# Input in batches of two tiles, with the low-rank projections in between

**Trace summary.** One profiled execution on the slowest core, in us unless ns is written; L12 is line 12 of the kernel. 1 busy time (PEld: TensorE's weight loads), 2 busy tenths in 40 slices (PEclk: granted clock), 3 DMA queues, 4 the chain that ended last, 5 costly groups with the idle time before them and its releaser, 6 DMA issues.

```text
span 609.6 us, 8904 instructions; the slowest of 8 cores (604.3 to 609.6 us)
## 1 busy us (share of the span) xinstructions
PE 531.5 (87%) x2966; PEld 388.6 (64%) x2966; DVE 306.4 (50%) x781; ACT 149.3 (24%) x342; POOL 81.0 (13%) x81
## 2 busy tenths in 40 slices
PE   0689999989997889879799988978988699999994
PEld 0588666658785778767677877857874244444461
DVE  5724332299796776655676785598433500000003
ACT  2721322232441412223332321321121110000001
POOL 1000000010151620240212330231000000000000
PEclk9879999999997999999999999999998799999999
DMA  7929411114104000052000000000207999999700
GB/s 243 323 71 282 154 36 35 34 52 139 37 1 160 31 2 1 1 152 109 1 2 1 2 2 2 1 1 2 91 15 240 314 329 311 333 316 325 243 1 34
DMA packets 25739, 67.49 MB, mean 111 GB/s; under 512 B 1808, under 2 KB 4240, under 8 KB 25568
## 3 DMA queue, kind: packets, MB, share of 16 engines
q1 hardware_dynamic: 25696, 66.92, 34.0%
HBM read 66.39 MB, written 0.52 MB: 110 GB/s over the span
## 4 chain that ended last, share of the span: by engine, by line
PE 73%; DVE 14%; issue 6%; ACT 4%; DMA 1%; DVEq 1%; POOL 0%; ACTq 0%; SPq 0%; POOLq 0%
PE psum L1290 19%; PE psum L1599 13%; PE psum L1417 12%; PE psum L1585 6%; PE psum L1425 4%; DVE arena L1127 3%; PE psum L1354 2%; PE psum L1329 2%; PE psum L1539 2%; DVE stats L805 2%; PE psum L1440 1%; PE psum L1341 1%; PE psum L1401 1%; PE psum L1267 1%; PE psum L1252 1%
## 5 line engine op out<-in xcount | busy, mean ns | idle before, releaser
L1290 PE MATMUL psum<-arena 128*128 128x130 f32 (+3 forms) x624 | 133.6, 376 | 1.3 <-DVE arena L853 1.3
L1417 PE MATMUL psum<-arena 128*128 128x128 f32 (+1 forms) x864 | 110.3, 278 | 24.0 <-DVE arena L1127 13.2
L1417 PEld LDWEIGHTS psum<-arena 128*128 128x128 f32 (+1 forms) x864 | 100.6, 189 | 37.0 <-issue 34.8
L1290 PEld LDWEIGHTS psum<-arena 128*128 128x128 f32 x624 | 99.8, 194 | 33.5 <-issue 1.4
L1599 PE MATMUL psum<-arena 128*128 128x512 f32 (+1 forms) x192 | 80.0, 573 | 1.7 <-DVE arena L1212 1.7
L551 POOL TENSOR_TENSOR arena<-arena,consts 128x512 f32<-128x512 f32 x45 | 57.1, 1272 | 180.8 <-PE psum L1417 123.1
L1599 PEld LDWEIGHTS psum<-arena 128*128 128x128 f32 x192 | 37.1, 196 | 40.6 <-issue 39.9
L1127 DVE STREAM_TRANSPOSE arena<-arena 32x128 f32<-32x128 f32 x180 | 54.5, 303 | 6.9 <-DVE arena L1065 0.5
L1222 DVE TENSOR_TENSOR arena<-psum,arena 128x512 f32<-128x512 f32 (+1 forms) x6 | 3.9, 647 | 102.7 <-PE psum L1599 102.7
L1585 PE MATMUL psum<-arena 128*128 128x512 f32 x88 | 38.8, 593 | 0.8 <-ACT arena L781 0.8
L642 ACT ACTIVATE arena<-psum 128x130 f32<-128x130 f32 (+3 forms) x39 | 13.1, 375 | 101.6 <-PE psum L1290 101.6
(11 more groups left out here) (244 smaller groups left out, 610.6 us busy)
## 6 DMA issues: line engine op xcount, KB each, us to landing
arena<-in_w_in SPq DMA_DIRECT2D x25, 512.0 KB, 5.1
arena<-in_w_down SPq DMA_DIRECT2D x22, 512.0 KB, 15.3
arena<-in_w_gate SPq DMA_DIRECT2D x5, 2048.0 KB, 21.5
arena<-in_w_up SPq DMA_DIRECT2D x5, 2048.0 KB, 25.4
arena<-in_x SPq DMA_DIRECT2D x8, 512.0 KB, 9.7
arena<-in_w_out SPq DMA_DIRECT2D x8, 512.0 KB, 8.3
arena<-in_rows SPq DMA_DIRECT2D x6, 512.0 KB, 15.5
arena<-in_lora SPq DMA_DIRECT2D x9, 256.0 KB, 7.5
```

Of the source, the lines that this page charges most:

```text
L1290: mm = pe.matmul(psum[:, 3 * (n % 2) + g, 0:cols], w_ring[n % RING][:, k, :], hT[:, k, first:first + cols], start=(k == 0), stop=(k == KT ...
L1417: mm = pe.matmul(b[0:cols, width * h:width * h + width], left(h), right(h), start=True, stop=True)
```

**Starting point.**

| what | value |
|---|---|
| median of 3 runs | 609.93 us (609.12 to 611.61) |
| profiled execution, its own time | 611.15 us |
| its span, slowest core | 609.6 us (cores 604.3 to 609.6) |
| PE busy / weight loads | 531.5 us (87%) / 388.6 us |
| DVE / ACT / POOL busy | 306.4 / 149.3 / 81.0 us |
| PE on the chain that ended last | 73% of the span |
| mean granted clock, cores 0 to 7 | 0.964 to 0.975 |

**Task.**

```python
h = layer_norm(x, ln_in_g, ln_in_b)
for l in range(DEPTH):
    p = h @ w_in[l]
    p_rw, p_na, p_mla = jnp.split(p, [RW_IN, RW_IN + NA_IN], -1)
    o_rw = rwkv7_mixer(p_rw, ...)
    o_na = neighbourhood_attention(p_na, rpb)
    o_mla = mla_attention(p_mla, ...)
    mix = jnp.concatenate([o_rw, o_na, o_mla], -1) @ w_out[l]
    h = layer_norm(DN_ALPHA * h + mix, ln1_g[l], ln1_b[l])
    ff = (jax.nn.silu(h @ w_ffn_gate[l]) * (h @ w_ffn_up[l])) @ w_ffn_down[l]
    h = layer_norm(DN_ALPHA * h + ff, ln2_g[l], ln2_b[l])
```

**Change tried.** The transposes go in five batches (tiles 0 and 1, 2 and 3, 4 and 5, 6 and 7, and 8). A batch takes four banks, each holding two channel groups of 256 columns; the banks rotate over six, and the other two take LK0 to LB. TensorE's order becomes: batches 0 and 1, LK0, batch 2, LK1, LK2, batch 3, LK3, LK4, batch 4, and then the rest as before. ScalarE evicts most batches, between square roots, odd tiles and the copies of LK0 to LK2; VectorE evicts two pairs of batch 3, and batch 4. GpSimd masks the halo of each slot by itself. The parameters and the first three weight tiles are loaded between the tiles of x. LK0 to LB now use banks 6 and 7 in turn.

```diff
--- before.py
+++ after.py
@@ -276,6 +276,17 @@
         eps_ready = signal("eps_ready")
         normed, sd_ready, turned = signal("normed"), signal("sd_ready"), signal("turned")
         h_turned, h_odd, h_masked, x_unit = signal("h_turned"), signal("h_odd"), signal("h_masked"), signal("x_unit")
+        BATCHES = [(0, 1), (2, 3), (4, 5), (6, 7), (8,)]
+        LAST_BATCH = len(BATCHES) - 1
+        BATCH_OF_SLOT = [0, 1, 1, 2, 2, 3, 3, 4]
+        TURN_BY_DVE = ((3, 1), (3, 3))
+        def turn_bank(batch, pair):
+            return (4 * batch + pair) % 6
+        def tile_bank(n, g):
+            return 6 + n % 2 if n <= SLOTS else 3 * (n % 2) + g
...
@@ -424,12 +435,18 @@
         def _(sp):
             sp.dma_start(x_ring[0], a["x"][0]).then_inc(x_in[0], 16)
             sp.dma_start(ident, a["consts"][:, 0:P]).then_inc(ident_in, 16)
+            def load_weights(n):
+                sp.dma_start(w_ring[n % RING], a["w_in"][n].rearrange("p (k m) -> p k m", k=KT)).then_inc(w_in[n % RING], 16)
             for t in range(1, 8):
                 sp.dma_start(x_ring[t], a["x"][t]).then_inc(x_in[t], 16)
+                if t == 1:
+                    sp.dma_start(par[:, :], a["par"]).then_inc(par_in, 16)
+                if 4 <= t < 7:
+                    load_weights(t - 4)
             sp.dma_start(x_ring[8][0:LAST], a["x"][8, 0:LAST]).then_inc(x_in[8], 16)
-            sp.dma_start(par[:, :], a["par"]).then_inc(par_in, 16)
-            for s in range(RING):
-                sp.dma_start(w_ring[s], a["w_in"][s].rearrange("p (k m) -> p k m", k=KT)).then_inc(w_in[s], 16)
+            for n in range(3, RING):
+                load_weights(n)
...
@@ -506,6 +523,17 @@
             for eps, value in ((eps_ln, LN_EPS), (eps_rms, RMS_EPS), (eps_gn, GN_EPS)):
                 pool.memset(eps, value).then_inc(*eps_ready.mark(value))
+            def mask_halos(s):
+                pool.wait_ge(*h_turned.at(BATCH_OF_SLOT[s]))
+                if s >= 5:
+                    pool.wait_ge(*h_odd.at(LAST_BATCH if s == 7 else 3))
+                halos = hT.rearrange("p k (s c) -> p k s c", s=SLOTS)[:, :, s, 0:SW:SW - 1]
+                mask = pcol("halo", 2 * s, 2).unsqueeze(1).to_broadcast([P, KT, 2])
+                pool.tensor_tensor(halos, halos, mask, ALU.mult).then_inc(*h_masked.mark(s))
+            for s in range(SLOTS):
+                mask_halos(s)
...
@@ -581,25 +609,60 @@
                 act.activation(x_ring[t], x_ring[t], ACT.Identity, bias=less_mean[:, t:t + 1],
                                scale=rs[:, t:t + 1]).then_inc(*x_unit.mark(t))
-            def channels(n, ks):
-
-                for k in ks:
-                    act.wait_ge(*turned.at(n, k))
-                    cols = slice(8 * P, COLS) if n == 2 else slice(HALF * n, HALF * n + HALF)
-                    act.activation(hT[:, k, cols], psum[:, k, 0:cols.stop - cols.start], ACT.Identity, bias=pcol("ln_b", k),
-                                   scale=pcol("ln_g", k)).then_inc(*h_turned.mark(n, k))
+            def channels(batch, first, n):
+                for pair in range(first, first + n):
+                    if (batch, pair) in TURN_BY_DVE:
+                        continue
+                    act.wait_ge(*turned.at(batch, pair))
+                    for k in (2 * pair, 2 * pair + 1):
+                        at0 = 256 * (k % 2)
+                        ins = act.activation(hT[:, k, 256 * batch:256 * batch + 256], psum[:, turn_bank(batch, pair), at0:at0 + 256],
+                                             ACT.Identity, bias=pcol("ln_b", k), scale=pcol("ln_g", k))
+                    ins.then_inc(*h_turned.mark(batch, pair))
+                    if pair == (2 if batch == 3 else 3):
+                        counts["h_turned", (batch,)] = h_turned.n
+            def copy_tile(n):
+                name, groups = TILES[n]
+                first = TAIL if groups is WINDOW else 0
+                for g, (_, w) in enumerate(groups):
+                    ins = act.activation(proj[name][:, first:first + w], psum[:, tile_bank(n, g), 0:w], ACT.Copy)
+                    first += w
+                ins.then_inc(*copied.mark(name))
             act.wait_ge(*eps_ready.at(GN_EPS))
-            for t in range(9):
+            for t in range(3):
                 deviation(t)
-                if t == 5:
-                    act.wait_ge(par_in, 16)
-                if t >= 2 and t % 2 == 0:
-                    unit_rows(t - 1)
-                if t >= 5:
-                    channels(0, {5: (0, 1), 6: (2, 3), 7: (4, 5), 8: (6, 7)}[t])
-            channels(1, range(0, KT, 2))
-            channels(2, range(0, KT, 2))
+            unit_rows(1)
+            act.wait_ge(par_in, 16)
+            channels(0, 0, 1)
+            deviation(3)
+            channels(0, 1, 1)
+            unit_rows(3)
+            channels(0, 2, 1)
+            deviation(4)
+            channels(0, 3, 1)
+            channels(1, 0, 1)
+            deviation(5)
+            channels(1, 1, 1)
+            unit_rows(5)
+            channels(1, 2, 1)
+            deviation(6)
+            channels(1, 3, 1)
+            act.wait_ge(*projected.at("LK0"))
+            copy_tile(0)
+            deviation(7)
+            channels(2, 0, 1)
+            unit_rows(7)
+            channels(2, 1, 1)
+            deviation(8)
+            channels(2, 2, 2)
+            for n in (1, 2):
+                act.wait_ge(*projected.at(f"LK{n}"))
+                copy_tile(n)
+            channels(3, 0, 4)
...
@@ -632,16 +695,14 @@
             for n, (name, groups) in enumerate(TILES):
+                if n < 3:
+                    continue
                 act.wait_ge(*projected.at(name))
                 if name in RING_FORMER:
                     act.wait_ge(*shifted.at(RING_FORMER[name]))
-                first = TAIL if groups is WINDOW else 0
                 if name == "NK0":
                     act.wait_ge(*eps_ready.at("window", "NV1"))
-                for g, (_, w) in enumerate(groups):
-                    ins = act.activation(proj[name][:, first:first + w], psum[:, 3 * (n % 2) + g, 0:w], ACT.Copy)
-                    first += w
-                ins.then_inc(*copied.mark(name))
+                copy_tile(n)
...
@@ -822,12 +883,24 @@
                 v.scalar_tensor_tensor(out=less_mean[:, t:t + 1], in0=mv[:, t, 0:1], scalar=-1.0, in1=rs[:, t:t + 1], op0=ALU.mult,
                                        op1=ALU.mult).then_inc(*normed.mark("scales", t))
-            def odd_channels(n):
-                for k in range(1, KT, 2):
-                    v.wait_ge(*turned.at(n, k))
-                    cols = slice(8 * P, COLS) if n == 2 else slice(HALF * n, HALF * n + HALF)
-                    v.tensor_scalar(hT[:, k, cols], psum[:, k, 0:cols.stop - cols.start], pcol("ln_g", k), pcol("ln_b", k), ALU.mult,
-                                    ALU.add).then_inc(*h_odd.mark(n, k))
+            def turned_channels(pair):
+                v.wait_ge(*turned.at(3, pair))
+                for k in (2 * pair, 2 * pair + 1):
+                    at0 = 256 * (k % 2)
+                    ins = v.tensor_scalar(hT[:, k, 768:1024], psum[:, turn_bank(3, pair), at0:at0 + 256], pcol("ln_g", k), pcol("ln_b", k),
+                                          ALU.mult, ALU.add)
+                ins.then_inc(*h_odd.mark(3, pair))
+            def last_channels():
+                v.wait_ge(*turned.at(LAST_BATCH, 0))
+                gain, shift = (pcol(name, 0, KT).unsqueeze(2).to_broadcast([P, KT, LAST]) for name in ("ln_g", "ln_b"))
+                tail = hT[:, :, 8 * P:COLS]
+                v.tensor_tensor(tail, psum[:, turn_bank(LAST_BATCH, 0), 0:KT * LAST].rearrange("p (k c) -> p k c", k=KT), gain,
+                                ALU.mult).then_inc(*dve_own.mark())
+                own()
+                v.tensor_tensor(tail, tail, shift, ALU.add).then_inc(*h_odd.mark(LAST_BATCH))
...
@@ -843,15 +916,10 @@
             v.tensor_scalar(keep, keep, -1.0, 1.0, ALU.mult, ALU.add).then_inc(*dve_own.mark())
             v.tensor_scalar(keep_low, keep_low, -1.0, 1.0, ALU.mult, ALU.add).then_inc(*dve_own.mark())
             v.tensor_scalar(ka_less, pcol("k_a", 0, 2), -1.0, 1.0, ALU.mult, ALU.add).then_inc(*dve_own.mark())
-            odd_channels(1)
-            odd_channels(2)
-
-            halos = hT.rearrange("p k (s c) -> p k s c", s=SLOTS)[:, :, :, 0:SW:SW - 1]
-            mask = pcol("halo", 0, 2 * SLOTS).rearrange("p (s c) -> p s c", s=SLOTS).unsqueeze(1).to_broadcast([P, KT, SLOTS, 2])
-            v.wait_ge(*h_turned.at(2, KT - 2))
-            v.wait_ge(*h_odd.at(2, KT - 1))
-            v.tensor_tensor(halos, halos, mask, ALU.mult).then_inc(*h_masked.mark())
-            own()
+            turned_channels(1)
+            turned_channels(3)
+            counts["h_odd", (3,)] = h_odd.n
+            last_channels()
...
@@ -1241,16 +1309,32 @@
         @block.tensor
         def _(pe):
```

(53 more changed lines are left out.)

**Outcome.** The edit saved 0.92% of the run time.

The change took 608.51 us (median of 20 runs), the kernel before 614.11 us (median of 20 runs, 609.12 to 617.37). The ratio is 0.9908, 95% interval 0.988 to 0.9937: 0.9% faster, about 5.6 us (0.0092 x 614.11). Three of the 20 runs of the change lay above 654 us, with the cores of one die clocked lower, and the ratio leaves them out; the others took 604.36 to 611.26 us. The profiled execution took 610.65 us, its longest span 609.1 us.

The account below looks back on a forecast made before the run. TensorE was taken to bound the start: 29.4 us of work from near 15.5 us ends LB at 45 us, plus 3 us waits about 48 instead of 54.6 us; 6.5 us gained gives 603.5 us (599.5 to 607.5).

Parts of the forecast that it names:

- the sum: TensorE's start up to LB: transposes 12.6 us, last batch 0.8 us, nine projections 16 us, together 29.4 us, plus 3 us waits.
- 3 us were allowed: Before LB: 3 us added to TensorE's work for waits for ScalarE, VectorE and the GpSimd masks.
- The slower case: Waits between small batches keep TensorE at half clock; nine projections cost 3.5 us each, about 617 us; chance of slower 0.06.
- The same loss, about 2 us, is likely again somewhere: Clock after a TensorE pause: 0.79 was granted from 37 to 45 us before; a loss of about 2 us likely again.
- What is saved before LB should mostly reach the end: After LB TensorE is nearly always busy and later waits hang on its progress, so the 6.5 us gained should mostly remain.

**Why the prediction was right or wrong.**

The prediction said that TensorE's pauses at the start would be filled with projections, that LB would end at 48 us instead of 54.6 us, that the 6.5 us would reach the end, and that the kernel would take 603.5 us (599.5 to 607.5), down from 609.93 us. Measured were 608.51 us against 614.11 us, ratio 0.9908 (0.988 to 0.9937).

**The main cause was predicted.** The kernel is faster because LK0 to LK4 are done while TensorE would wait for normalised rows. With the same batches, masks and loads but these five projections behind the last transpose, K1's matmuls start at 68.0 us on the median core, against 61.5 us with the change and 68.5 us before, and the kernel takes 1.0027 of before's time (0.9978 to 1.0075): nothing of the gain is left. Part of this is clock that TensorE loses in the pauses left open; the two are divided below.

**What failed is the level it started from.** "603.5 us" is 609.93 us less about 6.5 us, and 609.93 us was the median of three runs between 609.12 and 611.61 us. Of twenty runs of the same kernel ten took 609.1 to 612.3 us and ten 615.9 to 617.4 us, and their median, 614.11 us, lies in the gap between. With that level in place of 609.93 us the same gain would have given 607.7 us: 4.2 of the 5.0 us by which the prediction missed are this term, 0.8 us are the gain. The spans by core tell where the upper group comes from: in 25 further runs of the kernel before (median 611.74 us), nine took 615.7 to 616.5 us, and in each of them one or two cores took 614.0 to 614.9 us at a mean clock of 0.953 to 0.956, where the median core takes 607.2 us at about 0.97. No such core of the kernel before was profiled; three like it were, one of the change, one of the kernel before with its pauses filled and one of the change with the loads in the old order: at a mean clock of 0.950 to 0.953 each shows 0.73 of the clock from 245 to 270 us and a span about 7 us above the median core beside it. Three low runs in a row say little about where such a median lies. As a difference, 6.4 us were forecast and 5.6 us came; as a ratio, 0.9895 and 0.9908. That these came so near is in part luck: the start gained more than forecast, and the way behind it gave some back, which the sum did not hold.

**The start gained more than forecast.** LB was copied at 45.25 us on the slowest core of the change, not near 48 us; seen at K1's start the median core gained 7.0 us. On that slowest core the transposes began at 14.7 us (forecast 15.5), TensorE's pauses came to 2.0 us (0.92, 0.32 and 0.75 us; 3 us were allowed), and its work up to LB to about 28.6 us (29.4 us). Two sizes were off without deciding anything. A transpose was put at 0.20 us throughout (64 of them at 12.6 us; it is 12.8); measured were 0.23 us in the first batch (3.65 us for 16) and 0.12 us in the third (1.94 us for 16). An eviction of 256 columns, which is ScalarE's and no term of TensorE's sum, was estimated at 0.45 us and took 0.51 us (two in 1.02 us). Tile 7 was ready at 30.0 us, as forecast. The slower case, in which small batches keep the projections at half clock and 3.5 us each, did not come: LK0 took 2.02 us, LK1 and LK2 together 3.81 us.

**The clock was left out of the sum, and at the start it went the other way.** "The same loss, about 2 us, is likely again somewhere" stands beside the sum: 603.5 us holds none of it. At the start no such loss came. There the kernel before lost clock on six of eight profiled cores, and the change shows half clock on none before 45 us, with no pause of TensorE over 1.2 us between its first transposes and LB, where the kernel before had pauses of 2.3 us and more. Behind K1's start a loss did come, 2.6 us on the mean core in one trace of the change and 0.8 us in another. The kernel before with its two pauses filled by useless transposes shows what the clock is worth at the start: K1's start moved from 68.5 to 66.0 us on the median core. With the change's batches, masks and loads, the projections behind the transposes and useless transposes in the pauses, it was 65.4 us, 3.9 us later than with the change. So of the 7.0 us at the start about 2.5 us go with the clock and about 4 us are work done in the pauses, and about half a microsecond is left for batches and masks. The Trainium skill (TensorE: Matmul & The Clock Gate, What's actually happening) says that "the default state is throttled, and activity releases the throttle"; the transposes at 0.23 us in the first batch and 0.12 us in the third agree.

**A part of the path was not seen.** The sum left out the order of the loads. With x, parameters and weights loaded in the old order the first eviction waited 5.33 us for the parameters, and K1 started at 65.0 us, 3.5 us later than with the change; that kernel took 0.998 of before's time (0.994 to 1.0021). The early evictions depend on the 97.5 KB of parameters, and ScalarE's queue of work holds square roots behind them. The Trainium skill (DMA: Bandwidth & Descriptors, Queues, rings and completion order) says that each DMA engine consumes descriptors in the order of its ring; the trace agrees: issued behind x at 6.36 us they were there at about 19.1 us (on the slowest cores they landed 12.6 us after issue in the old order, and 6.6 us after it with the change). The 3.5 us here, the 2.5 us of clock and the 4 us of overlap are not to be added: each tells what is lost when one thing is taken away.

**"What is saved before LB should mostly reach the end" held with a loss on the way.** Of the 7.0 us on the median core, the spans by core kept 4.9 us: their mean is 607.5 us over 25 runs of before and 602.6 us over 17 of the change. In six runs of before and four of the change side by side on another chip they kept 6.8 us (608.2 and 601.4 us). From K1's start to the end the code is the same, but it took 538.8 to 539.7 us on the profiled cores of before and 538.5 to 548.0 us on those of the change, with TensorE at half clock in stretches near 111, 200 and 250 us (on the slowest core 0.73 of the clock from 245 to 270 us). Six useless transposes in the pause near 110 us took the half clock away there on all eight cores, and the kernel was not faster for it (0.9898 against 0.9873 for the change beside it, intervals overlapping): half clock near 199 us stayed on two cores, as on seven of 16 with the change. Why the same later code meets half clock more often after a shorter start is not settled. Over the profiled traces, the cores that had lost clock in the first 45 us had it again near 111 to 116 us in one case of 21, the others in 19 of 35 (without the run that fills the pause there); that is a correlation seen after the fact.

**What to carry to other kernels.**

Fill a pause of TensorE with work that has to be done anyway: the work is hidden, and the clock after the pause stays up as well; fillers without use give back only the second part, and that can be lost again later (the kernel before with filled pauses: 2.5 us earlier at K1's start, 0.9988 of the time). When the first use of a small operand moves forward, move its load forward too, since an engine that works in order carries the wait to everything behind it. Where the time is that of the slowest of eight cores with a clock of their own, forecast a difference and check it on the median core; the level of three runs is not a base for an absolute time.

**What the runs showed of the hardware that was not expected.**

- The granted clock reads 1.00 from 14 to 19 us in the change's trace, and yet the 16 transposes there took 3.65 us where later ones took 1.94 us. Before the first change of the clock that a core's trace records, durations tell its level, not the column.
- Half clock does not need a long pause: in the change it came after a pause of 0.75 us near 110 us that lay between products over 64 rows, on seven of 16 profiled cores, and on none of eight with that pause filled. The nine other cores had the same pause (0.72 to 0.75 us) and no half clock there, so the pause alone does not decide it. Nor does its length: in the kernel before, a core with a pause of 2.31 us between the first two rounds of transposes fell to half clock behind it, and one with 3.39 us did not.
- Half the columns are not half the time in ScalarE's eviction from PSUM with gain and bias: 0.51 us for 256 columns (two in 1.02 us), 0.77 us for 512 (three in 2.30 us). A plain copy of 130 columns took 0.28 us; the estimate of 0.45 us for 256 lay between this other form and the 512 columns, and came out too low.
